# Head projections of a delta-rule stage as three products of high and low parts, with sums of squares by products with ones

### What does this kernel compute?

```python
proj = x @ w_in[l]
dq, dk, dv, dz, db, da, aq, ak, av, ga, gb = jnp.split(proj, SPLIT_POINTS, axis=-1)
# DeltaNet, per head
qkv = jax.nn.silu(causal_depthwise_conv(jnp.concatenate([dq, dk, dv], axis=-1), conv_w))
q = l2_normalize(q) * (DN_HEAD_DIM ** -0.5)          # x * rsqrt(sum(x * x) + L2_EPS)
k = l2_normalize(k)
o = delta_rule_chunked(q, k, v, g, beta)
o = o * lax.rsqrt(jnp.mean(jnp.square(o), axis=-1, keepdims=True) + RMS_EPS)
o = o * norm_w * jax.nn.silu(z)
# attention, per head
scores = einsum(q, k) * (AT_HEAD_DIM ** -0.5)
p = softmax(where(key_valid, scores + rel_table[:, rel], NEG_INF))
# both branches
mix = (sigmoid(ga) * (ya @ w_branch_a) + sigmoid(gb) * (yb @ w_branch_b)) @ w_out
```

### What does the change do?

Three things change.

- In the delta stage x and each head's weights are split into a high part (rounded to float32r) and a low part (what is left), and each chunk of a projection is three products: high by high, high by low x, low weight by high x. x is split in setup, on ScalarE and VectorE; the weights head by head, the high part on ScalarE and the low part on GpSimd. The fillers' counts grow with them. The last head's fillers are whole float32 products as before, and the value weights now come through the head weights' buffers.
- The sums of squares of q and k are products of squares (made by channel on ScalarE) with a column of ones; the transposes of q go. The output's sum of squares is one square over 512 columns on ScalarE and a reduction on VectorE.
- The attention bias holds two pairs of heads; pairs 2 and 3 are loaded from DRAM during the attention phase instead of being copied on GpSimd. The attention phase no longer splits x, and its loops over pairs are unrolled. Part of the output weights moves to a buffer of its own in the merge.

```diff
 # setup, ScalarE (in the loop over even c) and VectorE (behind the copy of ba)
+                for high in (c, c + 1):
+                    nc.scalar.copy(T["xh"][:, high, :].bitcast(F32R), xT[:, high, :]).then_inc(xh_ready, 1)
...
+            for c in range(KC):
+                dve.wait_ge(xh_ready, c + 1)
+                nc.vector.tensor_tensor(T["xl"][:, c, :].bitcast(F32R), xT[:, c, :], T["xh"][:, c, :], ALU.subtract)
 # delta, TensorE
+            def split_projection(g, c, part, head1):
+                if c == 0 and part == 0:
+                    pe.wait_ge(lo_ready[g], head1 - 1)
+                w, x = ((w_hi, xh), (w_hi, xl), (w_lo, xh))[part]
+                mm = nc.tensor.matmul(ps[g % 2][:, :], w[:, g % 2, c, :].bitcast(F32R), x[:, c, :].bitcast(F32R),
+                                      start=(c == 0 and part == 0), stop=(c == KC - 1 and part == 2))
...
+                def sums_of_squares(i):
+                    for n in range(TT):
+                        mm = nc.tensor.matmul(ps[2][:, TT * i + n:TT * i + n + 1], sq[:, i, n * P:(n + 1) * P], ones[:, 0:1],
+                                              start=True, stop=True)
+                    mm.then_inc(ssq_psum[i], 1)
...
-                for g, bank in ((0, 2), (2, 4)):
-                    pe.wait_ge(silu_done[g], now)
...
-                fill(8)
+                fill(30)
...
-                    fill(1)          # the two fills of a level of the inverse
-                    fill(1)
+                    fill(3)
+                    fill(2)
...
-                fill(3)              # ahead of the output's transposes
+                fill(9)
 # delta, GpSimd: low(1) ahead of the masks, low(2) and low(3) around keep_causal, low(0) behind the body
+            def low(g, turn):
+                pool.wait_ge(hi_ready[g], turn)
+                nc.gpsimd.tensor_tensor(w_lo[:, g % 2, :, :].bitcast(F32R), w_head[:, g, :, :], w_hi[:, g % 2, :, :],
+                                        ALU.subtract).then_inc(lo_ready[g], 1)
 # delta, ScalarE: high(1) behind the root, high(2) behind Y of level 2, high(3) behind wTn, high(0) behind the body
+            def high(g, turn):
+                before, done = ((2, turn), (3, turn), (0, turn + 1), (1, turn + 1))[g]
+                act.wait_ge(w_ready[g], 16 * turn + 16)
+                act.wait_ge(proj_done[before], done)
+                nc.scalar.copy(w_hi[:, g % 2, :, :].bitcast(F32R), w_head[:, g, :, :]).then_inc(hi_ready[g], 1)
...
+                    if g < 2:
+                        act.wait_ge(silu_done[g], head1)
+                        nc.scalar.activation(sq[:, g, :], ch[:, g, :], ACT.Square) \
+                            .then_inc(ksq_ready if g else qsquare_ready, 1)
...
-                for n in range(TT):
-                    a = nc.scalar.activation(sq[:, 2, n, :], ps[7][:, n * P:(n + 1) * P], ACT.Square,
-                                             accum_out=osq[:, 0, n:n + 1])
+                nc.scalar.activation(sq[:, 0, :], ps[7][:, :], ACT.Square).then_inc(osq_ready, 1)
 # delta, VectorE
+                nc.vector.tensor_reduce(osq[:, 0, :], sq[:, 0, :].rearrange("p (n i) -> p n i", n=TT), AX.X,
+                                        ALU.add).then_inc(o_sum, 1)
 # attention
+                if j > 1:
+                    sp.wait_ge(sc_ready[1][TT - 1], j - 1)
+                    for e in range(2):
+                        sp.dma_start(bias[:, j % 2, e, :], rel_window(rel_scratch, 2 * j + e)).then_inc(bp_in[j], 16)
...
-            nc.gpsimd.tensor_copy(bias_pair[:, :, :], bias[:, 0:2, :]).then_inc(bp_ready, 1)
```

More of the change, by code:

```diff
@@ L99, in setup_phase @@
     gc_psum, gc_ready = mem.sem("gc_psum"), mem.sem("gc_ready")
+    xh_ready = mem.sem("xh_ready")
     ident, upper, ones = T["ident"], T["upper"], T["ones"]
@@ L260, in _, with rel_window @@
             nc.vector.tensor_copy(T["gcT"][:, :], ps[7][0:HEADS * TT, 0:P]).then_inc(gc_ready, 1)
+def rel_window(rel_scratch, h):
+    return bass.AP(tensor=rel_scratch.tensor, offset=h * (SEQ + P), ap=[[1, P], [1, SEQ]])
 def delta_phase(nc, mem, T, ps, w_in, rel_table, rel_scratch, gc_rows):
@@ L306, in delta_phase @@
     dn_done = S("dn_done")
+    hi_ready, lo_ready = mem.sems("dhi_ready", 4), mem.sems("dlo_ready", 4)
+    ksq_ready, qsquare_ready, ssq_psum = S("ksq_ready"), S("qsquare_ready"), mem.sems("ssq_psum", 2)
+    o_sum = S("o_sum")
     av_in, aq_in = S("av_in"), mem.sems("aq_in", 2)
@@ L310, in delta_phase @@
     rel_in, rel_built, rel_out, bias_in = S("rel_in"), S("rel_built"), S("rel_out"), S("bias_in")
-    ident, upper, masks = T["ident"], T["upper"], T["masks"]
+    ident, upper, ones, masks = T["ident"], T["upper"], T["ones"], T["masks"]
     xT, GT, cw, dnT, eps = T["xT"], T["GT"], T["cw"], T["dnT"], T["eps"]
     w_head = T["w_head"]
+    xh, xl = T["xh"], T["xl"]
+    w_hi, w_lo = mem.sb("dw_hi", [P, 2, KC, P]), mem.sb("dw_lo", [P, 2, KC, P])
     ch = mem.sb("by_channel", [P, 3, SEQ])
@@ L346, in delta_phase @@
     on = mem.sb("on", [P, TT, P])
-    sq = mem.sb("sq_scratch", [P, 3, TT, P])
+    sq = mem.sb("squares", [P, 2, SEQ])
     osq = mem.sb("osq", [P, 4, TT])
     EXT = SEQ + P
-    w_av = mem.sb("w_av", [P, KC, AW])
     w_pair = T["aoT"][:, :, :].rearrange("p j (b n) -> p (j b) n", n=P)
@@ L388, in _ @@
             sp.wait_ge(rel_out, 16)
[L390 to L393, removed]
+            for h in range(4):
+                sp.dma_start(bias[:, h // 2, h % 2, :], rel_window(rel_scratch, h)).then_inc(bias_in, 16)
             for g, at in enumerate((AQ0, AK0)):
@@ L398, in _ @@
                 for g in range(4):
-                    sp.wait_ge(proj_done[g], m)
+                    sp.wait_ge(lo_ready[g], m - 1)
                     load(g, m)
@@ L405, in _ @@
                         load_decays(m)
+            for g in range(4):
+                sp.wait_ge(lo_ready[g], HEADS - 1)
+                sp.dma_start(w_head[:, g, :, :], w_in[:, AV0 + g * P:AV0 + (g + 1) * P].rearrange(
+                    "(c p) n -> p c n", p=P)).then_inc(av_in, 16)
         @block.tensor
@@ L416, in projection @@
                     mm.then_inc(proj_done[g], 1)
+            def split_projection(g, c, part, head1):
[4 more added lines that the diff above has]
+                                      start=(c == 0 and part == 0), stop=(c == KC - 1 and part == 2))
+                if c == KC - 1 and part == 2:
+                    mm.then_inc(proj_done[g], 1)
             for g in range(2, 4):
@@ L427, in attention_product @@
                         pe.wait_ge(tap_done[2][3], HEADS)
-                        pe.wait_ge(av_in, 16)
+                        pe.wait_ge(av_in, 64)
                     elif g == 1:
@@ L453, in body @@
                 now = h + 1
-                groups = 4 if fillers else TT + 2
-                queue = [(g, c) for g in range(groups) for c in range(KC)]
+                if fillers:
+                    queue = [(g, c, part) for g in range(4) for c in range(KC) for part in range(3)]
+                else:
+                    queue = [(g, c, None) for g in range(TT + 2) for c in range(KC)]
                 def fill(n):
+                    if not fillers and n < len(queue):
+                        n = (n + 2) // 4
                     for _ in range(min(n, len(queue))):
-                        g, c = queue.pop(0)
+                        g, c, part = queue.pop(0)
                         if not fillers:
@@ L462, in fill @@
                             continue
-                        if c == 0:
+                        if c == 0 and part == 0:
                             if g == 0:
@@ L471, in fill @@
                                 pe.wait_ge(tap_done[1][3], now + 1)
-                        projection(g, c, now + 1, ps[g % 2])
+                        split_projection(g, c, part, now + 1)
+                def sums_of_squares(i):
[3 more added lines that the diff above has]
+                    mm.then_inc(ssq_psum[i], 1)
                 pe.wait_ge(silu_done[1], now)
@@ L481, in body @@
                 mm.then_inc(kk_psum, 1)
+                pe.wait_ge(ksq_ready, now)
+                sums_of_squares(1)
                 pe.wait_ge(silu_done[0], now)
@@ L486, in body @@
                 mm.then_inc(kq_psum, 1)
-                for g, bank in ((0, 2), (2, 4)):
-                    pe.wait_ge(silu_done[g], now)
-                    for n in range(TT):
-                        mm = nc.tensor.transpose(ps[bank][:, n * P:(n + 1) * P], ch[:, g, n * P:(n + 1) * P], ident[:, :])
-                    mm.then_inc(tok_psum[g], 1)
-                fill(8)
+                pe.wait_ge(qsquare_ready, now)
+                sums_of_squares(0)
+                pe.wait_ge(silu_done[2], now)
+                for n in range(TT):
+                    mm = nc.tensor.transpose(ps[4][:, n * P:(n + 1) * P], ch[:, 2, n * P:(n + 1) * P], ident[:, :])
+                mm.then_inc(tok_psum[2], 1)
+                fill(30)
```

(101 more changed lines are left out.)

12 lines of the change are left out of this document (2 added, 10 removed).

### What does the profiler show before the change?

How to read it: one execution, slowest core, us unless ns; L and a number is a source line. 1 busy time by engine, 2 the same in 40 slices (tenths; PEclk the granted TensorE clock), 3 DMA queues, 4 the chain that set the end, 5 groups by cost and what they waited for, 6 DMA issues and landing times. The chain is left out here.

```text
span 1704.4 us, 23664 instructions
## 1 busy us (share of the span) xinstructions
PE 1413.7 (83%) x8249; PEld 798.0 (47%) x8250; DVE 492.3 (29%) x949; ACT 299.9 (18%) x816; POOL 270.5 (16%) x368
## 2 busy tenths in 40 slices
PE   7999999999999987999969478898879679976900
PEld 5455655555422225887445334554444344533400
DVE  1545444554122222333217511011101100100137
ACT  1233322333112232222010000111101101110100
POOL 1211011111011111000120011222212112211223
PEclk8999999999966667999979589998979979987955
DMA  3621111100010004334036058899999986999563
GB/s 102 199 56 46 53 43 55 43 25 1 4 33 25 12 0 111 99 92 166 25 140 262 0 198 287 308 395 397 397 358 387 396 324 223 389 397 358 209 244 133
DMA packets 180121, 298.07 MB, mean 175 GB/s; under 512 B 11648, under 2 KB 81408, under 8 KB 180080
## 3 DMA queue, kind: packets, MB, share of 16 engines
q1 hardware_dynamic: 168240, 270.96, 45.0%
q0 software_dynamic: 11008, 25.45, 4.0%
q10 hardware_dynamic: 832, 1.11, 0.2%
HBM read 286.96 MB, written 22.84 MB: 182 GB/s over the span
## 5 line engine op out<-in xcount | busy, mean ns | idle before, releaser
L1744 PE MATMUL bank<-expert_gu,gathered_xT 128*64 128x256 f32 x2048 | 255.3, 406 | 49.2 <-DMA expert_gu<-in_expert_w_gate_up_dram 37.4
L413 PE MATMUL bank<-xT,w_head 128*128 128x512 f32 x480 | 241.0, 613 | 1.2 <-PEq L78 1.2
L1744 PEld LDWEIGHTS bank<-expert_gu,gathered_xT 128*64 128x64 f32 x2048 | 162.1, 146 | 130.6 <-DMA expert_gu<-in_expert_w_gate_up_dram 39.3
L1885 DVE SCALAR_TENSOR_TENSOR hidden<-gate,slot_w,bank 128x128 f32<-128x128 f32 x64 | 22.2, 347 | 416.0 <-ACT gate L1856 416.0
L1751 PE MATMUL bank<-expert_down,hiddenT 128*64 128x512 f32 x512 | 125.3, 610 | 0.6 <-issue 0.6
L413 PEld LDWEIGHTS bank<-xT,w_head 128*128 128x128 f32 x480 | 78.8, 190 | 48.5 <-issue 42.4
L1856 ACT ACTIVATE gate<-bank 128x128 f32<-128x128 f32 x64 | 17.8, 278 | 355.9 <-PE bank L1744 355.9
L905 PE MATMUL bank<-xT,w_pair 128*128 128x512 f32 x96 | 75.1, 875 | 4.1 <-DMA w_pair<-in_w_in_dram 4.1
L590 POOL TENSOR_TENSOR LO<-LT_diagonal,level_blocks 128x256 f32<-128x256 f32 x48 | 38.2, 828 | 233.1 <-DVE LT_corner L756 233.1
L1192 DVE TENSOR_TENSOR w_lo<-w_tile,w_hi 128x1024 fp32r<-128x1024 f32 (+1 forms) x32 | 35.7, 1118 | 125.2 <-ACT w_hi L1146 125.2
L1673 POOL DMA_INDIRECT y_rows<-expert_y,row_col x64 | 64.1, 1001 | 49.1 <-POOL row_col L1670 48.3
(11 more groups left out here) (361 smaller groups left out, 2041.4 us busy)
## 6 DMA issues: line engine op xcount, KB each, us to landing
expert_gu<-in_expert_w_gate_up_dram SPq DMA_DIRECT2D x64, 2048.0 KB, 17.9
expert_down<-in_expert_w_down_dram SPq DMA_DIRECT2D x64, 1024.0 KB, 17.5
w_head<-in_w_in_dram SPq DMA_DIRECT2D x32, 512.0 KB, 3.8
choices<-y_rows SPq DMA_DIRECT2D x24, 512.0 KB, 15.0
w_tile<-in_w_in_dram SPq DMA_DIRECT2D x16, 512.0 KB, 4.0
w_tile<-in_w_branch_a_dram SPq DMA_DIRECT2D x8, 512.0 KB, 5.2
w_pair<-in_w_in_dram SPq DMA_DIRECT2D x6, 512.0 KB, 3.8
x_rows<-in_x_dram SPq DMA_DIRECT2D x4, 512.0 KB, 6.6
```

Source lines behind the costliest of these rows:

```text
L413: mm = nc.tensor.matmul(bank[:, :], w_head[:, g, c, :], xT[:, c, :], start=(c == 0), stop=(c == KC - 1))
L1744: mm = nc.tensor.matmul(bank[parts[a], 0:2 * P], x[:, c, part], halves[:, a, :, :], start=(c == 0), stop=(c == KC - 1))
```

### How long did it take before?

| what | before |
|---|---|
| median of 3 runs | 1696.37 us |
| the profiled execution, its own time | 1706.1 us |
| its span | 1704.4 us |
| TensorE busy | 1413.7 us (83%) |
| VectorE, ScalarE, GpSimd busy | 492.3, 299.9, 270.5 us |
| the core's mean granted clock | 0.873 |

### What was predicted before the run?

The prediction took TensorE to set the pace in the delta stage. From 1696 us it took 44 saved by split products, added 16 of waits and 6 of setup, and took 2 for attention: 1672 us, range 1648 to 1698.

### What happened to the run time?

The edit cost 0.82% of the run time.

| | before | changed |
|---|---|---|
| median of 36 runs | 1698.85 us | 1707.9 us |
| range of the runs | 1680.22 to 1708.72 us | 1700.27 to 1727.69 us |
| ratio to before, 95% interval | | 1.0082 (1.0061 to 1.0104) |
| the profiled execution, its own time | 1706.1 us | 1703.47 us |
| its span | 1704.4 us | 1701.8 us |

A forecast was written before the change was run, and what follows sets the result against it.

The forecast's parts named there:

- should just fit before their consumers: Delta stage: GpSimd's subtractions for the weights' low parts, 2.35 us each, were expected to finish before their consumers need them.
- I count these as equal: Delta stage: dropping the transposes of q's four tiles and adding eight one-column products was taken to cost TensorE nothing net.
- The saving of 6.2 us a head: Delta stage: three split products, 0.675 us, replace a 0.87 us whole one; 0.195 us a chunk, 44 us over seven heads.
- The other waits: Delta stage: 0.9 us at a head's end, 1.1 us before the state recurrence, a little in the inverse; 2.3 us a head.
- Setup: Before the gates: eight more half-size casts and eight half-size subtractions, about 0.52 us each, some 8 us, 6 kept.
- Attention: Attention stage: the first bias copy, 1.04 us, and half of GpSimd's splits go, saving 2 us.
- The way to a slower kernel that the forecast named: New waits lower TensorE's clock; two heads at 1.2 GHz cost some 37 us more each, giving 1746 us; slower: chance 0.1.

### Why was the prediction wrong?

The forecast was 1672 us, 24 us faster than the 1696 known then; the kernel came out 0.8% slower, at a median of 1707.9 us. The main cause is one cast on ScalarE that stands too late in its program order: TensorE waited for what hangs on it, and ran slow behind the wait, in six heads.

- **The step that failed: that GpSimd's subtractions, 2.35 us each, "should just fit before their consumers".** They make the low parts of the weights, and the forecast put no wait for them into its sum. Their length was right (2.42 us), their start was not asked for. ScalarE issues the first group's high part behind the next head's SiLUs and two table loads of 1.28 us, and so in six of the seven heads with split products TensorE waited 3.25 us for the low part. It then ran eight products at 1.2 GHz, which cost another 1.6 us. This is the main cause of the outcome: with that one cast moved ahead of the SiLUs, and nothing else, the head fell from 51.4 to 46.3 us and the kernel to 0.9925 of the time before (0.9896 to 0.9954), from 1.0082.
- **"I count these as equal": the four transposes of q against the eight one-column products that sum squares.** They are not: with whole float32 projections but the new sums a head took 50.23 us where it had taken 48.75, so 1.48 us a head, some 10 us in all. Four one-column products took 0.81 us, and there are two such groups; the four transposes took half of 0.88 us. A one-column product still loads a whole tile of squares as weights: the trace has two loads of 0.19 us for each, and one of 0.14 us for each transpose. From group to group that comes to 0.10 and 0.11 us a load.
- **The saving of 6.2 us a head by three split products in place of a whole one** was too large. A whole product took 0.87 us and a split one 0.23 us in long rows, but most split ones stand in groups of two or three between products of other shapes: three took 0.89 us from start to start there, not 0.675, where a single whole one had taken 1.06. With the cast moved, a head less its waits is 46.33 - 1.26 = 45.07 us; with whole products and no waits it was 50.23, so the saving is 5.2 us. The Trainium skill, FP8 and Floating Point Precision, section TensorE Precision Notes, gives true FP32 four passes through the array; the long rows agree, 0.87 us to 0.2265, or 3.8 to 1.
- **The other waits** were foreseen in place, and sized too large: 0.40 us at the head's end (0.9 forecast) and 0.86 us before the state recurrence (1.1 forecast), 1.26 us a head instead of 2.3.
- **Setup**: 6 us forecast, 5.8 us in the traces, and that is luck. The forecast added up casts and subtractions of x on the way to the gates. The traces have the casts holding up the transposed copies of x, so that the products behind them started 2.74 us later, and these products taking 3.14 us longer at a granted clock of 0.50 instead of 0.66; the subtractions, 0.61 us each on VectorE, cost nothing.
- **Attention**: 2 us forecast, 17.2 us in the traces. The forecast looked at the bias and at GpSimd; the unrolled loops, which it did not look at, alone made that stage of the kernel before 11.7 us shorter and the kernel 0.989 of its time (0.9833 to 0.9947). GpSimd's split of x put back into the changed kernel changed nothing (168.7 against 168.9 us). The other 5.5 us came only together with the split products of the delta stage: with whole products there and the changed attention stage it took 174.4 us. Why is open.
- **The way to a slower kernel that the forecast named**, waits that let TensorE's clock fall, was the right mechanism with the wrong size: eight products in each of six heads, about 10 us, not two whole heads and 74 us.

The errors of the delta stage add up where they should. Up to the output of the last head it was to gain 28 us and lost 15.5 us by the trace. The misplaced cast (30 us by the output of the last head) and the sums (10 us) make 40 of these 43; the saving, 1.0 us a head too large, and the other waits, sized 1.0 us a head too large, cancel. By the end of attention the traces put the changed kernel 5.1 us behind, while the runs as a whole say some 14 us; where the other 9 us lie stays open.

### What carries over to other kernels?

When work is split into a chain over three engines, find where each link stands in its engine's program order before asking how long it takes: a 1 us cast behind a table load made TensorE wait 3.25 us and then run slow for another 1.6 us. Fillers that get shorter expose every such place, and the wait is paid once per turn of the loop. A reduction over partitions by a product with one column costs the weight loads of the whole tile (here two of 0.19 us), so compare it with the transpose it replaces (one of 0.14 us) by the loads, not by the columns.

### What did the runs show of the hardware that was not expected?

A tiny VectorE instruction can take as long as a GpSimd one. In the changed kernel the product of two 128x4 tiles behind the decay's scaling took 2.30 us while GpSimd subtracted; with the cast moved the same instruction took 0.15 us, ahead of GpSimd's next subtraction at 166.93 us. The two rows, of the changed kernel and of the one with the cast moved:

```profile
171.35 2.30 DVE L811 TENSOR_TENSOR coef<-coef,head_gates 128x4 f32<-128x4 f32 x1
```

```profile
166.44 0.15 DVE L812 TENSOR_TENSOR coef<-coef,head_gates 128x4 f32<-128x4 f32 x1
```

It started 0.22 us after GpSimd's subtraction and ended as the first of the two did. The Trainium skill, SBUF — State Buffer, section Who interferes with whom, says that a VectorE instruction with two SBUF inputs contends with a GpSimd instruction that reads SBUF, and that the port pair they share is an exclusive lock; the trace agrees, as VectorE was held for the rest of the subtraction. It cost nothing that the trace shows, as TensorE was waiting for the same subtraction.

A 3.25 us wait of TensorE was followed by eight products at 1.2 GHz; the waits of 0.86 and 0.40 us in the same head were not, with a granted clock of 1.00 behind them.
